# Eight transposes of an expert's extra rows moved from the body ahead into the expert's own branch

## The chip, the cores and the metric

The kernel runs on one core of a Trainium2 chip. The metric is device time in microseconds; the number used is the median of several executions. The profile is of one execution.

## The reference

A two-layer encoder trunk over 512 tokens of width 1024, all in fp32. Layer 0: RMSNorm, multi-head latent attention, then a dense SwiGLU. Layer 1: windowed grouped-query attention, then a mixture of experts in which each token goes to two of eight SwiGLU experts of hidden width 2048. The change touches the experts only:

```python
def swiglu(h, w_gate, w_up, w_down):
    return (jax.nn.silu(h @ w_gate) * (h @ w_up)) @ w_down

    top_val, top_idx = lax.top_k(logits, TOP_K)
    gates = jax.nn.softmax(top_val, axis=-1)
    ...
    for e in range(N_EXPERTS):
        y = y + combine[:, e:e + 1] * swiglu(t, w_gate[e], w_up[e], w_down[e])
```

The 1024 pairs of token and expert make 128 rows per expert on average; how many an expert gets depends on the data.

## The kernel before

Matrix products with 128 rows are done in three passes (`passes`, lines 559 to 561): operands are split into a high part, which ScalarE copies, and a low part, which VectorE makes by subtraction (`lo_part`, line 1386), and TensorE multiplies high by high, high by low, low by high. PSUM has eight banks of 128 x 512.

The expert stage is a loop over the eight experts on every engine. Each engine reads the expert's row count and takes one of two bodies (`by_count`): `FEWER` for an expert with more than 128 rows, `ONE` for one with at most 128. `FEWER` treats the first 128 rows as a tile and up to 32 further rows, "few" ones, apart: these are multiplied in plain fp32, straight from the raw weights (line 778 for gate and up, line 751 for down), against `f_xb` (`xT_few`), the transposed extra rows. Should an expert have more than 160 rows, later turns follow.

Rows are gathered by GpSimd from `hn_rows` into `XG[0]` (`rows_a`, the tile) and `XG[1]` (`rows_b`, the extra rows) by an indirect DMA. TensorE transposes them against the identity, eight 128 x 128 blocks (`unit_x`, line 681). For the tile, ScalarE and VectorE then make `xT_hi` and `xT_lo`; for the extra rows VectorE copies 32 columns of each block into `xT_few` with two copies (line 1556).

A body has 8 steps over the hidden width, 256 each. A step does the gate and up product of its slice (24 matmuls of 512 columns), the few-row gate and up product, and the down projection of the step before (12 matmuls, and few-row ones). Weights come in 1 MB loads issued by SyncE: `raw_gu` twice and `raw_down` once a step. In a `FEWER` body the load for step s+2 waits until the few-row product of step s has read the raw buffer.

The joint between two experts is software-pipelined. At the end of body e, TensorE transposes the next tile (`rows_a`), turns its last hidden product, and, unless e is the last, runs `first_gate_up` (the next expert's step 0 product of the tile, into bank 4), waits for the gather of `rows_b`, and does `few_x`: the eight transposes of the next expert's `rows_b` into banks 3 and 5. Then comes the last down projection of e, and then the loop's branch. VectorE does `first_step` there: low parts of step 1's weights (`lo_gu`) with the first hidden product (line 1564) ahead of the last of them, the two `few_x` copies right behind that hidden product, then two `lo_down`. Ahead of the loop both engines do the same for expert 0, and VectorE then also computes the gates with three small instructions (lines 1573 to 1575). As the next expert's kind isn't known in body e, every body and the part ahead of the loop transposes and copies 32 extra rows, whether the next expert has any or not.

Behind the branch, TensorE's step 0 in a `FEWER` body waits for `xlo_ev[1]` (the copies) and runs the few-row gate and up product; ScalarE takes half of it (`gu_few_half`), VectorE adds (`gu_few`, lines 1621 and 1622). Each instruction queue is in order.

Of the kernel before, what the change touches and what calls it, by code (L numbers as in the profile page):

```python
# [50 lines left out]
NE = 8  # L51
ED = 2048
FB = 256
FEW = 32
FFN_STEPS = FFN // FB
MOE_STEPS = ED // FB
# [6 lines left out]
def build_trunk(nc, a, out):  # L63
# [108 lines left out]
    f_xb = r("xT_few", [P, KD, FEW])  # L172
# [71 lines left out]
    with ctx:  # L244
        PS = ctx.enter_context(nc.psum_tensor("PS", [P, 8, 512], F32))
# [28 lines left out]
        xu_tr, xhi_ev, xlo_ev = ([sem(f"{n}{t}") for t in range(2)] for n in ("xu_tr", "xhi_ev", "xlo_ev"))  # L274
# [11 lines left out]
        xg_ready = [sem(f"xg_ready{i}") for i in range(2)]  # L286
# [9 lines left out]
        WIDE = (0, 1, 2, 3)  # L296
        X_BANKS = ((4, 5), (6, 7))
        MOE_BANKS = (4, 5, 6, 1)
        FEW_BANKS = (3, 5)


        HALVES = (slice(0, HD), slice(HD, P))
# [4 lines left out]
        U_MOE, S_MOE = 2, FFN_TOTAL  # L307
# [3 lines left out]
        def shares(kind, k):  # L311


            nt, few = kind
            return (k,) if nt == 1 and not few else (k // 2, k // 2)
# [219 lines left out]
        def _(pe):  # L535
# [140 lines left out]
            def unit_x(t, banks=None):  # L676

                for hf in range(2):
                    for k in range(4):
                        c = 4 * hf + k  # L680
                        last = pe.transpose(PS[:, (banks or X_BANKS[t])[hf], k * P:(k + 1) * P],  # L681
                                            XG[t][:, c * P:(c + 1) * P], IDN[:, :])
                    last.then_inc(xu_tr[t], 1)
# [8 lines left out]
                                  f_hg[0][:, k, :], f_lg[0][:, k, :], k == 0, k == KD - 1)  # L692
                last.then_inc(gu0_done, 1)

            def few_x(u):

                pe.wait_ge(xlo_ev[1], u * 2)
                unit_x(1, FEW_BANKS)

            def unit(u, s0, par0, n, kind, source, more, free, before_last, b_behind_a=False, chained=None, e=None):  # L700


                nt, few = kind
                two = shares(kind, 2)
                four = shares(kind, 4)
                if nt == 2:
                    source(1)
                    if b_behind_a:

                        pe.wait_ge(xlo_ev[0], u * 2 + 2)  # L710
                    unit_x(1)

                def to_columns(s, after_first=False):

                    for t in range(nt):

                        if after_first and t == 0:
                            pe.wait_ge(h0_ready, chained + 1)
                        else:
                            pe.wait_ge(h_ready, s * 4 + (1 if few else (t + 1) * four[0]))  # L720
                        for c in range(2):
                            last = pe.transpose(PS[:, 6 + t, c * P:(c + 1) * P], f_h[t][:, c * P:(c + 1) * P],  # L722
                                                IDN[:, :])
                            if after_first and c == 0 and kind == ONE:
                                last.then_inc(gu_done, 2)
                        last.then_inc(ht_tr, two[0])
# [59 lines left out]
                if chained is None:  # L786
                    to_columns(s0 + (n - 1))
                    before_last()
                else:

                    pe.wait_ge(h_ready, (s0 + (n - 1)) * 4 + (2 if few else 4))
                    before_last()
                    to_columns(s0 + (n - 1))
                    if few:
                        few_to_columns(s0 + (n - 1))
                    if nt == 1:
                        pe.reg_load(rows_next, CNT[0:1, bass.ds(e + 1, 1)])
                    with pe.If(e < NE - 1):
                        first_gate_up(u + 1, s0 + n)
                        if nt == 1:  # L800
                            pe.wait_ge(xg_ready[1], e * 16 + 32)
                            few_x(u + 1)
                down(s0 + (n - 1), (par0 + n - 1) % 2, False, True)

            def ffn_x():
# [8 lines left out]
            for u in range(2):  # L814
                def source(t, u=u):
                    pe.wait_ge(xn_ready, NT + 2 * u + t + 1)
# [172 lines left out]
            pe.wait_ge(xg_ready[0], 16)  # L989
            unit_x(0)  # L990
            first_gate_up(U_MOE, S_MOE)
            pe.wait_ge(xg_ready[1], 16)
            few_x(U_MOE)
            rows_next = pe.alloc_register("rows_next")
            pe.reg_load(rows_next, CNT[0:1, 0:1])
            with pe.Fori(0, NE) as e:
# [360 lines left out]
        def _(dve):  # L1357
# [122 lines left out]
            for h in range(HEADS):  # L1480
                for qt in range(NT):
                    i = NT * h + qt
# [54 lines left out]
            def unit_x_low(u, t, banks=None):  # L1537
                for hf in range(2):
                    dve.wait_ge(xhi_ev[t], u * 2 + (hf + 1))
                    k, tok = slice(4 * hf, 4 * hf + 4), slice(t * P, (t + 1) * P)  # L1540
                    lo_part(f_xl[:, k, tok], PS[:, (banks or X_BANKS[t])[hf], :].rearrange("p (k q) -> p k q", k=4),
                            f_xh[:, k, tok]).then_inc(xlo_ev[t], 1)
# [6 lines left out]
                    between()  # L1549
                lo_part(f_ld[par][:, 1, :], f_rd[par][:, 1, :], f_hd[par][:, 1, :]).then_inc(lo_d, 1)  # L1550

            def few_x(u):

                dve.wait_ge(xu_tr[1], u * 2 + 2)
                for hf in range(2):
                    dve.tensor_copy(f_xb[:, 4 * hf:4 * hf + 4, :],  # L1556
                                    PS[:, FEW_BANKS[hf], :].rearrange("p (k q) -> p k q", k=4)[:, :, 0:FEW])\
                        .then_inc(xlo_ev[1], 1)

            def first_step(i, s, behind_hidden=None):  # L1560

                def hidden():
                    dve.wait_ge(sg0_done, i + 1)
                    tt(f_h[0][:, :], f_sg[0][:, :], PS[:, 4, FB:2 * FB], ALU.mult).then_inc(h0_ready, 1)
                    if behind_hidden:
                        behind_hidden()

                if isinstance(i, int) and i == 0:

                    lo_gu(s + 1, 1, hidden, (1,))  # L1570
                    lo_down(s, 0)
                    dve.wait_ge(silu_set, 1)
                    link(ts(g_s1[:, :], g_e[:, :], 1.0, None, ALU.add))
                    link(dve.reciprocal(G12[:, 0:NT], g_s1[:, :]))
                    tt(G12[:, NT:2 * NT], g_e[:, :], G12[:, 0:NT], ALU.mult)
                else:
                    lo_gu(s + 1, 1, hidden)
                    lo_down(s, 0)

            def unit(u, s0, par0, n, kind, more, before_last, behind_x=None, chained=False):  # L1580
                nt, few = kind
# [3 lines left out]
                    dve.sem_inc(h_ready, 4)  # L1585
                if nt == 2:
                    unit_x_low(u, 1)
                if behind_x:
                    behind_x()

# [275 lines left out]
            lo_gu(S_MOE, 0, halves=(1,))  # L1866
            lo_gu(S_MOE + 1, 1, halves=(0,))
            unit_x_low(U_MOE, 0)
            first_step(0, S_MOE, lambda: few_x(U_MOE))

            def expert(e, turn, kind):
                u = e + (U_MOE + NE * turn)
                s0 = e * MOE_STEPS + (S_MOE + turn * NE * MOE_STEPS)
                unit(u, s0, 0, MOE_STEPS, kind, True, lambda: unit_x_low(u + 1, 0), chained=True)
                with dve.If(e < NE - 1):
                    first_step(e + (NE * turn + 1), s0 + MOE_STEPS, (lambda: few_x(u + 1)) if kind[0] == 1 else None)

            with dve.Fori(0, NE) as e:
                n = dve.value_load(CNT[0:1, bass.ds(e, 1)], min_val=0, max_val=CAP)
# [164 lines left out]
```

## Time and profile before

| | us |
|---|---|
| median of 3 runs | 1594.54 |
| the three runs | 1594.54, 1590.9, 1596.25 |
| the profiled execution, its own time | 1589.57 |
| its span in the profile | 1587.7 |

The profile lists instructions with start and length in microseconds from the span's start. PE is TensorE's matmuls, PEld its weight loads, DVE VectorE, ACT ScalarE, POOL GpSimd, SPq the issue of a DMA by SyncE. A bracket at the end of a timeline row gives the engine's idle time before it and what ended it; "issue" is idle time for which the profile shows no other engine. PEclk is the clock granted to TensorE as a share of 2.4 GHz. Matmuls overlap in the records: one of 512 columns is listed at 0.39 us, and the next starts 0.23 us later. An fp32 matmul or transpose of plain fp32 may leave more than one record. A row with x8 merges eight instructions.

### The profile page before, as it was taken

The page shows a single profiled execution, that of the slowest core. Times are in us where ns is not written, and L with a number is a line of the kernel's source. Part 1 is how long each engine was busy: PE and PEld are TensorE (multiplying, and loading weights), DVE is VectorE, ACT ScalarE, POOL GpSimd, SP SyncE. Part 2 cuts the span into 40 slices and gives each one's busy share as a digit, 9 for nine tenths or more (in the row PEclk, how much of TensorE's full clock was granted, in tenths as well). Part 3 has the DMA queues.
Part 4 walks back from the last instruction along what each step waited for, and adds up shares of the span by engine and source line. Part 5 has one row for each costly group of instructions (what it writes and reads, how often), then busy time and mean ns, then how long its engine had stood idle before and what let it go on. Part 6 is the DMA issues. An engine that isn't in the chain of part 4 may idle for free.

```text
span 1587.7 us, 22206 instructions
## 1 busy us (share of the span) xinstructions
PE 1474.9 (93%) x7770; PEld 1122.7 (71%) x7771; DVE 1041.2 (66%) x1615; ACT 859.9 (54%) x1379; POOL 44.1 (3%) x46
## 2 busy tenths in 40 slices
PE   6999999999999999979996999999999999999990
PEld 3677678888878888866555666676778788887660
DVE  3478746455565455566525776776779898897873
ACT  2455515443454434455533766666677777776662
POOL 1000000000000000000001001001010101000000
PEclk9999999999999999989986999999999999999995
DMA  6200145555355541110024767658789898896754
GB/s 250 80 0 1 48 191 183 201 185 198 120 219 189 202 170 60 54 57 1 1 96 155 304 242 278 241 235 312 279 330 423 330 402 362 344 419 265 286 199 187
DMA packets 54936, 321.36 MB, mean 202 GB/s; under 512 B 7776, under 2 KB 8672, under 8 KB 21088
## 3 DMA queue, kind: packets, MB, share of 16 engines
q1 hardware_dynamic: 50128, 307.54, 49.8%
q0 software_dynamic: 4752, 13.11, 2.2%
q8 instruction: 30, 0.49, 0.1%
q14 instruction: 26, 0.21, 0.0%
HBM read 312.24 MB, written 12.58 MB: 205 GB/s over the span
## 4 chain that ended last, share of the span: by engine, by line
PE 84%; DVE 6%; DMA 3%; ACT 3%; issue 2%; SPq 0%; ACTq 0%; DVEq 0%; POOLq 0%; POOL 0%
PE PS L559 21%; PE PS L561 21%; PE PS L560 21%; PE PS L904 4%; PE PS L778 3%; DMA raw_gu<-in_moe_gu 2%; PE PS L574 2%; PE PS L751 2%; PE PS L660 2%; PE PS L722 1%; DVE lo_gu L1386 1%; PE PS L888 1%; ACT hi_gu L1011 1%; PE PS L925 1%; PE PS L681 1%
## 5 line engine op out<-in xcount | busy, mean ns | idle before, releaser
L1386 DVE TENSOR_TENSOR lo_gu<-raw_gu,hi_gu 128x1024 fp32r<-128x1024 f32 x348 | 405.8, 1220 | 81.3 <-ACT hi_gu L1011 80.6
L1011 ACT ACTIVATE hi_gu<-raw_gu 128x1024 fp32r<-128x1024 f32 x348 | 343.2, 1054 | 40.2 <-DMA raw_gu<-in_moe_gu 33.7
L559 PE MATMUL PS<-hi_gu,xT_hi 128*128 128x512 f32 x864 | 346.9, 401 | 12.3 <-DVE lo_gu L1386 7.0
L561 PE MATMUL PS<-hi_gu,xT_lo 128*128 128x512 f32 x864 | 339.4, 393 | 0.0
L560 PE MATMUL PS<-lo_gu,xT_hi 128*128 128x512 f32 x864 | 339.0, 392 | 0.0
L1386 DVE TENSOR_TENSOR lo_down<-raw_down,hi_down 128x1024 fp32r<-128x1024 f32 x172 | 205.3, 1219 | 77.9 <-ACT hi_down L1011 77.8
L559 PEld LDWEIGHTS PS<-hi_gu,xT_hi 128*128 128x128 f32 x864 | 163.7, 189 | 47.1 <-DVE lo_gu L1386 8.0
L561 PEld LDWEIGHTS PS<-hi_gu,xT_lo 128*128 128x128 f32 x864 | 163.4, 189 | 35.6
L560 PEld LDWEIGHTS PS<-lo_gu,xT_hi 128*128 128x128 f32 x864 | 163.6, 189 | 32.0
L1011 ACT ACTIVATE hi_down<-raw_down 128x1024 fp32r<-128x1024 f32 x172 | 174.7, 1050 | 2.1 <-DMA raw_down<-in_moe_down 1.5
L559 PE MATMUL PS<-hi_down,hT_hi 128*128 128x512 f32 x432 | 172.7, 400 | 2.6 <-DVE hT_lo L1386 2.6
L560 PE MATMUL PS<-lo_down,hT_hi 128*128 128x512 f32 x432 | 169.2, 392 | 0.0
L561 PE MATMUL PS<-hi_down,hT_lo 128*128 128x512 f32 x432 | 168.5, 390 | 0.0
L1204 ACT ACTIVATE silu<-PS 128x256 f32<-128x256 f32 x100 | 38.3, 384 | 166.5 <-PE PS L561 166.4
L559 PEld LDWEIGHTS PS<-hi_down,hT_hi 128*128 128x128 f32 x432 | 81.0, 188 | 31.0 <-issue 11.5
L1011 ACT ACTIVATE hT_hi<-PS 128x256 fp32r<-128x256 f32 x108 | 39.4, 385 | 112.6 <-PE PS L722 111.0
L1617 DVE TENSOR_TENSOR hidden<-silu,PS 128x256 f32<-128x256 f32 x100 | 41.3, 414 | 83.8 <-ACT silu L1204 83.8
L561 PEld LDWEIGHTS PS<-hi_down,hT_lo 128*128 128x128 f32 x432 | 81.1, 188 | 17.7
L560 PEld LDWEIGHTS PS<-lo_down,hT_hi 128*128 128x128 f32 x432 | 81.1, 188 | 15.8
L1386 DVE TENSOR_TENSOR hT_lo<-PS,hT_hi 128x256 fp32r<-128x256 f32 x108 | 43.6, 420 | 34.0 <-ACT hT_hi L1011 33.1
L778 PE MATMUL PS<-raw_gu,xT_few 128*32 128x256 f32 x1024 | 61.9, 382 | 1.0 <-DVE xT_few L1556 0.6
L904 PE MATMUL PS<-swa_wo,swa_oT 128*128 128x512 f32 x128 | 58.3, 599 | 0.9 <-ACT swa_oT L1011 0.9
(241 smaller groups left out, 1813.3 us busy)
## 6 DMA issues: line engine op xcount, KB each, us to landing
raw_gu<-in_moe_gu SPq DMA_DIRECT2D x130, 1024.0 KB, 7.7
raw_down<-in_moe_down SPq DMA_DIRECT2D x64, 1024.0 KB, 8.1
raw_gu<-in_ffn_gu SPq DMA_DIRECT2D x44, 1024.0 KB, 5.0
raw_down<-in_ffn_down SPq DMA_DIRECT2D x22, 1024.0 KB, 4.8
w_qkv<-in_swa_w_qkv SPq DMA_DIRECT2D x6, 1024.0 KB, 8.5
swa_wo<-in_swa_w_o SPq DMA_DIRECT2D x2, 2048.0 KB, 8.4
y<-expert_rows SPq DMA_DIRECT2D x4, 1024.0 KB, 9.7
mla_wo<-in_mla_w_o SPq DMA_DIRECT2D x1, 3072.0 KB, 10.8
```

What stands on the lines that cost most here:

```text
L559: pe.matmul(dst, xh, wh, start=start, stop=False)
L560: pe.matmul(dst, xh, wl, start=False, stop=False)
L561: return pe.matmul(dst, xl, wh, start=False, stop=stop)
L574: last = pe.matmul(PS[:, 4 + t % 2, :], m_xT[:, k, t * P:(t + 1) * P], m_wd[:, k, 0:QR + KVR], start=k == 0, stop=k == KD - 1)
L660: last = pe.matmul(PS[:, 7, :], m_v[:, c, h * P:(h + 1) * P], m_pT[b][:, c, :], start=c == 0, stop=c == NT - 1)
L751: last = pe.matmul(PS[FEW * j:FEW * (j + 1), 2, 0:FB], f_hbT[:, c, :], f_rd[par][:, c, j * FB:(j + 1) * FB], start=first and c == 0, stop= ...
L778: last = pe.matmul(PS[FEW * j:FEW * (j + 1), 5, 0:FB], f_xb[:, 4 * hf + k, :], f_rg[par][hf][:, k, g * FB:(g + 1) * FB], start=k == 0, sto ...
L904: last = pe.matmul(PS[:, bank, :], s_o[:, c, r_, t * P:(t + 1) * P], s_wo[c][:, r_, n * 512:(n + 1) * 512], start=c == 0 and r_ == 0, stop ...
L1011: return act.activation(dst, src, ACT.Copy)
L1204: act.activation(f_sg[t][:, :], PS[:, 4 + t, 0:FB], ACT.Silu)\
L1386: return tt(dst, src, hi.bitcast(F32), ALU.subtract)
L1617: tt(f_h[t][:, :], f_sg[t][:, :], PS[:, 4 + t, FB:2 * FB], ALU.mult)\
```

## The change

`few_x` and its banks (3 and 5) are gone from both engines, in the loop's bodies and ahead of the loop. The transposes of `rows_b` now stand at the start of the `FEWER` body of the expert that they belong to, into banks 6 and 7, ahead of its step 0; VectorE's two copies stand at the start of its `FEWER` body. A `ONE` body does neither, and raises the two counters by hand, so that GpSimd's gathers and the later waits count on. The matmuls, their number and their operands stay as they are.

```diff
--- before.py
+++ after.py
@@ -296,7 +296,6 @@
         WIDE = (0, 1, 2, 3)
         X_BANKS = ((4, 5), (6, 7))
         MOE_BANKS = (4, 5, 6, 1)
-        FEW_BANKS = (3, 5)
 
 
         HALVES = (slice(0, HD), slice(HD, P))
@@ -692,23 +691,20 @@
                                   f_hg[0][:, k, :], f_lg[0][:, k, :], k == 0, k == KD - 1)
                 last.then_inc(gu0_done, 1)
 
-            def few_x(u):
-
-                pe.wait_ge(xlo_ev[1], u * 2)
-                unit_x(1, FEW_BANKS)
-
             def unit(u, s0, par0, n, kind, source, more, free, before_last, b_behind_a=False, chained=None, e=None):
 
 
                 nt, few = kind
                 two = shares(kind, 2)
                 four = shares(kind, 4)
-                if nt == 2:
+                if nt == 2 or few:
                     source(1)
                     if b_behind_a:
 
                         pe.wait_ge(xlo_ev[0], u * 2 + 2)
                     unit_x(1)
+                else:
+                    pe.sem_inc(xu_tr[1], 2)
 
                 def to_columns(s, after_first=False):
 
@@ -797,9 +793,6 @@
                         pe.reg_load(rows_next, CNT[0:1, bass.ds(e + 1, 1)])
                     with pe.If(e < NE - 1):
                         first_gate_up(u + 1, s0 + n)
-                        if nt == 1:
-                            pe.wait_ge(xg_ready[1], e * 16 + 32)
-                            few_x(u + 1)
                 down(s0 + (n - 1), (par0 + n - 1) % 2, False, True)
 
             def ffn_x():
@@ -989,8 +982,6 @@
             pe.wait_ge(xg_ready[0], 16)
             unit_x(0)
             first_gate_up(U_MOE, S_MOE)
-            pe.wait_ge(xg_ready[1], 16)
-            few_x(U_MOE)
             rows_next = pe.alloc_register("rows_next")
             pe.reg_load(rows_next, CNT[0:1, 0:1])
             with pe.Fori(0, NE) as e:
@@ -1549,21 +1540,11 @@
                     between()
                 lo_part(f_ld[par][:, 1, :], f_rd[par][:, 1, :], f_hd[par][:, 1, :]).then_inc(lo_d, 1)
 
-            def few_x(u):
-
-                dve.wait_ge(xu_tr[1], u * 2 + 2)
-                for hf in range(2):
-                    dve.tensor_copy(f_xb[:, 4 * hf:4 * hf + 4, :],
-                                    PS[:, FEW_BANKS[hf], :].rearrange("p (k q) -> p k q", k=4)[:, :, 0:FEW])\
-                        .then_inc(xlo_ev[1], 1)
-
-            def first_step(i, s, behind_hidden=None):
+            def first_step(i, s):
 
                 def hidden():
                     dve.wait_ge(sg0_done, i + 1)
                     tt(f_h[0][:, :], f_sg[0][:, :], PS[:, 4, FB:2 * FB], ALU.mult).then_inc(h0_ready, 1)
-                    if behind_hidden:
-                        behind_hidden()
 
                 if isinstance(i, int) and i == 0:
 
@@ -1585,6 +1566,14 @@
                     dve.sem_inc(h_ready, 4)
                 if nt == 2:
                     unit_x_low(u, 1)
+                elif few:
+                    dve.wait_ge(xu_tr[1], u * 2 + 2)
+                    for hf in range(2):
+                        dve.tensor_copy(f_xb[:, 4 * hf:4 * hf + 4, :],
+                                        PS[:, 6 + hf, :].rearrange("p (k q) -> p k q", k=4)[:, :, 0:FEW])\
+                            .then_inc(xlo_ev[1], 1)
+                else:
+                    dve.sem_inc(xlo_ev[1], 2)
                 if behind_x:
                     behind_x()
 
@@ -1866,14 +1855,14 @@
             lo_gu(S_MOE, 0, halves=(1,))
             lo_gu(S_MOE + 1, 1, halves=(0,))
             unit_x_low(U_MOE, 0)
-            first_step(0, S_MOE, lambda: few_x(U_MOE))
+            first_step(0, S_MOE)
 
             def expert(e, turn, kind):
                 u = e + (U_MOE + NE * turn)
                 s0 = e * MOE_STEPS + (S_MOE + turn * NE * MOE_STEPS)
                 unit(u, s0, 0, MOE_STEPS, kind, True, lambda: unit_x_low(u + 1, 0), chained=True)
                 with dve.If(e < NE - 1):
-                    first_step(e + (NE * turn + 1), s0 + MOE_STEPS, (lambda: few_x(u + 1)) if kind[0] == 1 else None)
+                    first_step(e + (NE * turn + 1), s0 + MOE_STEPS)
 
             with dve.Fori(0, NE) as e:
                 n = dve.value_load(CNT[0:1, bass.ds(e, 1)], min_val=0, max_val=CAP)
```

## Rows read from the trace of the kernel before

**Rows 1.** The page, parts 1 and 5: busy time, and one group of instructions.

```profile
PE 1474.9 (93%) x7770; PEld 1122.7 (71%) x7771; DVE 1041.2 (66%) x1615; ACT 859.9 (54%) x1379; POOL 44.1 (3%) x46
...
L778 PE MATMUL PS<-raw_gu,xT_few 128*32 128x256 f32 x1024 | 61.9, 382 | 1.0 <-DVE xT_few L1556 0.6
```

**Rows 2.** Stretches by expert (0 and 4): span, busy by engine, PEclk, DMA share, GB/s.

```profile
866.00:963.00 97.00, 94.31 (x697) 66.83 (x696) 74.59 (x103) 63.45 (x91) 0.94 (x1) 1.00 0.70 266
...
1238.70:1309.70 71.00, 69.62 (x323) 57.09 (x322) 63.02 (x68) 53.85 (x68) 5.75 (x4) 1.00 0.92 376
```

**Rows 3.** Timeline where expert 4 is entered: start, length, engine, line, operation, idle before.

```profile
1238.57 1.03 PE L681 MATMUL PS<-identity,rows_b 128*128 128x128 f32 x8
...
1239.36 0.48 PE L559 MATMUL PS<-hi_down,hT_hi 128*128 128x512 f32 x1
...
1242.58 1.09 ACT L1011 ACTIVATE gain_b<-PS 128x512 f32<-128x512 f32 x2 [1.53 <-PE PS L561]
...
1251.43 0.44 PE L722 MATMUL PS<-identity,hidden 128*128 128x128 f32 x2 [0.62 <-DVE hidden L1617]
```

**Rows 4.** Timeline where expert 0 is entered, all engines.

```profile
866.26 1.04 PE L681 MATMUL PS<-identity,rows_b 128*128 128x128 f32 x8
...
867.33 0.49 DVE L1556 COPY xT_few<-PS 128x128 f32<-128x128 f32 x2
...
867.87 1.93 PE L778 MATMUL PS<-raw_gu,xT_few 128*32 128x256 f32 x32 [0.58 <-DVE xT_few L1556]
...
868.87 2.36 DVE L1386 TENSOR_TENSOR lo_down<-raw_down,hi_down 128x1024 fp32r<-128x1024 f32 x2
...
871.55 0.16 DVE L1575 TENSOR_TENSOR gates<-e,gates 128x4 f32<-128x4 f32 x1
...
872.86 0.41 DVE L1621 TENSOR_TENSOR gu_few<-PS,gu_few_half 32x256 f32<-32x256 f32 x1 [1.15 <-issue]
...
883.66 0.50 PE L559 MATMUL PS<-hi_gu,xT_hi 128*128 128x512 f32 x1 [1.56 <-DVE lo_gu L1386]
```

**Rows 5.** Timeline where expert 1 is entered.

```profile
965.39 2.35 DVE L1386 TENSOR_TENSOR lo_down<-raw_down,hi_down 128x1024 fp32r<-128x1024 f32 x2
...
967.93 1.93 PE L778 MATMUL PS<-raw_gu,xT_few 128*32 128x256 f32 x32 [0.35 <-issue]
```

**Rows 6.** Timeline where expert 7 is entered.

```profile
1452.03 2.00 ACT L1011 ACTIVATE hi_down<-raw_down 128x1024 fp32r<-128x1024 f32 x2
...
1454.16 2.35 DVE L1386 TENSOR_TENSOR lo_down<-raw_down,hi_down 128x1024 fp32r<-128x1024 f32 x2
...
1455.29 1.93 PE L778 MATMUL PS<-raw_gu,xT_few 128*32 128x256 f32 x32
```

**Rows 7.** The chain that ended last, behind the entry to expert 7.

```profile
1455.36 1.91 PE PS L778 x32
...
1458.13 8.36 DMA raw_gu<-in_moe_gu
```

**Rows 8.** Timeline of TensorE alone, around 691 us and ahead of expert 0.

```profile
691.18 0.39 PE L871 MATMUL PS<-swa_kT_hi,swa_qT 128*128 128x256 f32 x1 [3.91 <-DVE swa_qT L1386]
...
856.26 1.94 PE L681 MATMUL PS<-identity,rows_a 128*128 128x128 f32 x8 [7.66 <-DMA rows_a<-hn_rows,slot_gather]
...
862.40 0.59 PE L561 MATMUL PS<-hi_gu,xT_lo 128*128 128x512 f32 x1
...
862.83 0.40 PE L559 MATMUL PS<-hi_gu,xT_hi 128*128 128x512 f32 x1
...
863.07 0.40 PE L560 MATMUL PS<-lo_gu,xT_hi 128*128 128x512 f32 x1
```

**Rows 9.** Stretches around the same two places, columns as in rows 2.

```profile
692.00:694.00 2.00, 0.78 (x6) 0.59 (x4) 1.08 (x5) 0.00 (x0) 0.00 (x0) 0.54 1.02 416
...
860.00:862.00 2.00, 2.00 (x7) 1.52 (x6) 0.69 (x1) 0.00 (x0) 0.00 (x0) 0.50 0.87 260
...
862.00:864.00 2.00, 2.00 (x9) 1.60 (x8) 0.00 (x0) 0.00 (x0) 0.00 (x0) 0.79 0.01 2
```

## The prediction

> **What bounds the kernel now.** I read the page's first part, then its costliest groups, the stretches expert by expert, and the timeline at the joint between experts. TensorE is busy 93% of the span [rows 1]. In the stretch of a one-tile expert it is busy 69.62 of 71.0 us, while VectorE has 63.02; in the first expert, which has extra rows, 94.31 of 97.0 us against 74.59 [rows 2]. So in the expert stage TensorE sets the time, work taken off its queue is worth its full length, and any stall put into it is paid unless a later wait swallows it. The group of line 778 has 1024 records [rows 1]; each fp32 matmul leaves two, and an expert with extra rows runs 16 matmuls in each of 8 steps, so 1024 / 256 = 4 experts have extra rows. By where these records lie they are experts 0, 1, 2 and 7; experts 3, 4, 5 and 6 have one tile. No later turn runs, so there are eight entries into an expert body, and the eight times eight transposes of rows_b are one set ahead of each.
>
> **What is removed: four entries into one-tile experts.** The transposes stand ahead of the last down projection. Where one-tile expert 4 is entered they start at 1238.57 and the next matmul at 1239.36 [rows 3]: 0.79 us of TensorE's queue. The two copies on VectorE (0.49 us together) go too, but VectorE isn't what TensorE needs next, so I count them at nothing. Does the 0.79 us survive? Behind the joint ScalarE waits for the last down projection, 1.53 us, before it copies the rows out [rows 3]; its work then, and the transfers that wait for that projection, all move up with it. The 0.62 us that TensorE waits later for VectorE's hidden product [rows 3] hangs on that same chain. Between 0.6 (part of it lost to that wait) and 1.2 us (the copies' 0.4 us count as well) I take 0.79: 4 x 0.79 = 3.2 us saved. The two semaphore increments that a one-tile body now does on PE and DVE are covered by work in flight.
>
> **What is moved: four entries into experts with extra rows.** The 0.79 us of transposes only change places. New is that the few-row gate-up (line 778) now stands right behind them in the queue and waits for the two copies, and that on VectorE the copies stand behind both lo_down subtractions and the loop's branch, where before they stood right behind the hidden product. TensorE can't pass that wait. The price is the delay of the first L778 matmul.
>
> Entry to expert 0. Now: transposes at 866.26, copies at 867.33, L778 at 867.87, after a wait of 0.58 us [rows 4]. So from the start of the transposes to L778 it takes 1.61 us with VectorE free. After the change VectorE first does lo_gu, lo_down (two, from 868.87 for 2.36 us) and the three small gate instructions, the last at 871.55, and then enters the loop: its first instruction behind it is gu_few at 872.86, 1.15 us after the last one ended, with no other engine to wait for [rows 4]. The copies take that place; a little earlier at most, since lo_down starts when ScalarE's hi_down is ready. They run 872.8 to 873.3, and L778 starts at 873.3 instead of 867.87: 5.4 us. Bounds: 5.0 if VectorE's 0.4 us ahead comes back, 5.6.
>
> Entries to experts 1 and 2. L778 starts at 967.93, 0.35 us of branch behind the last work [rows 5]. Without the transposes ahead, the body is entered 0.79 us earlier, at 967.14; plus 1.61 us gives 968.75. VectorE ends lo_down at 965.39 + 2.35 = 967.74 [rows 5], before the last transpose ends (968.2), and its sequencer can pass the branch while the second lo_down runs. So 0.8 us each. Bounds: 0.8, and 1.4 if VectorE's 1.15 us of loop entry is seen again behind 967.74 (967.74 + 1.15 + 0.49 = 969.4). I take 0.8, as in both entries the last instruction ahead of the branch is a long one: 1.6 us for two.
>
> Entry to expert 7, behind a one-tile expert with no few-row down projection to cover VectorE. L778 starts at 1455.29; lo_down ends at 1454.16 + 2.35 = 1456.51 [rows 6], set by hi_down on ScalarE (1452.03 + 2.00) and so not earlier. The copies run to 1457.0: 1.7 us. With loop entry exposed it is 2.8.
>
> Is such a stall given back? In expert 7 the chain that ended last goes from L778 straight to the issue of the next weights and their 8.36 us of transfer from 1458.13 [rows 7]: the load of step 2 waits for step 0's few-row matmuls, as these read the raw buffer. In expert 0 TensorE waits 1.56 us at step 2 for lo_gu [rows 4], the end of that chain. As chain and TensorE start together from L778, a delay of L778 moves both, and nothing is given back.
>
> **TensorE's clock in the 5.4 us stall.** TensorE stood idle for 3.91 us until 691.18 [rows 8], and in the next stretch, 692 to 694, the granted clock was 0.54 [rows 9], about the half level of 1.2 GHz. The stall at expert 0 is longer, so I expect the same fall. What it costs: ahead of that entry, at 0.50 [rows 9], eight transposes took 1.94 us where they take 1.04 in rows 4, and the nine matmuls until 862.83 started some 0.43 us apart instead of 0.23 [rows 8]; the clock rose between 862 and 864 [rows 9]: 0.9 + 1.8 = 2.7 us. But this is lost mostly in step 1, where the 1.56 us wait of step 2 gives back about 1.5. Net 1.2 us; bounds 0 (no fall) and 2.7 (nothing given back). At the other entries the stalls are under 2 us and I count nothing. The Trainium skill says in "TensorE: Matmul & The Clock Gate", Part 1, that half rate is the array's default and that idleness brings it back until the array has been busy again; by that rule the term is there and the sum is +6.8; with no fall it would be +5.6. The trace agrees with it at 691 us.
>
> **Sum.** 5.4 + 1.6 + 1.7 + 1.2 - 3.2 = +6.7 us. Against the profiled execution's own 1589.57 us (span 1587.7) that is 1596.3; that execution lay 5 us below the median of the runs shown, 1594.54, so against the median it is 1601.2; I say 1600.5, since the three runs reach further below their median than above it. The gathers and scatters on GpSimd are not moved in effect: in the queue each gather stands behind a scatter that waits for the copies out, which come behind the last down projection, and only the next expert needs its rows.
>
> **Rivals.** (a) *Forecast*: stalls at the four entries outweigh what is removed, +6.7; without the clock's fall +5.5. Chance 0.55.
> (b) *Not slower: the wait at step 2 swallows the stalls.* If the transfers of step 2 don't start late with L778, or land sooner than now, each of four entries gives back up to 1.5 us: 3.9 + 0 + 0 + 0.2 - 3.2 = +0.9, and with the savings at their upper bound of 1.2 each -0.7. So 1594 to 1595.5, no change. For it speaks that the wait is there; against it that the load is issued only after L778 [rows 7]. It decides from about 0.8 us given back per entry. Chance 0.30. To be faster by 0.3% it would need the stall at expert 0 to be absent, 0.05.
> (c) *Branches cost more.* VectorE's 1.15 us is exposed behind every branch, and the clock's loss is paid whole: 5.6 + 2.7 + 2 x 1.4 + 2.8 - 4 x 0.6 = +11.5, 1606. For it speaks the 1.15 us in expert 0, against it the 0.35 us of TensorE [rows 5]. Chance 0.10. The Trainium skill, "Runtime: NRT & Kernel Launch", Instruction fetch mechanics, says that a taken branch to code not yet fetched halts the engine until a transfer brings it; by that rule this rival is the likely one and the time some 1606. The 1.15 us in expert 0 may be such a halt; the 0.35 us of TensorE speaks against a large one at each entry.
>
> **How the numbers follow.** A measurement here can tell about 0.3%, 4.8 us, from no change. (a) lies at 5.5 to 6.7, just past it, and (c) beyond; (b) is within. Some of (a) may fall back under the bound, as its smaller sum is close to it. Slower 0.58, same 0.36, faster 0.06. The range goes from (b)'s low end, less some spread of the median (the three runs lie 5 us apart), 1592.5, to (c), 1606.
>
> **What would show it.** In the changed kernel's trace: only four sets of rows_b transposes, each behind the down projection; at expert 0 TensorE waiting some 5 us for xT_few with the granted clock at about half after it; 0.6 to 1 us at experts 1 and 2; about 1.3 us at expert 7 behind lo_down; one-tile experts 0.8 us shorter each; step 2's wait for lo_gu unchanged near 1.5 us. I'm wrong if VectorE reaches its copies at expert 0 before 871, or if the step-2 waits shrink by as much as the entries grow.

## The result and the profile after

| | before | after |
|---|---|---|
| median of 20 runs, us | 1591.71 | 1595.63 |
| ratio after / before, 95% interval | | 1.0022 (1.0011 to 1.0032) |
| profiled execution, us | 1589.57 | 1596.71 |
| its span, us | 1587.7 | 1594.9 |

The change makes the kernel slower by 0.22%, 3.5 us (the medians are 3.9 us apart): less than half a per cent, and under the 0.3% that the prediction set as its bound for "slower", so in its terms "no change", to which it gave 0.36. The forecast was +6.7 us, and 1600.5 us in all; of the 4.9 us that this total is too high, 2.8 are the median of three runs, 1594.54, where twenty give 1591.71. The two profiled spans differ by 7.2 us, twice as much as the runs do. That gap is what had to be explained. One of the 20 runs after took 2176.05 us at a granted clock of 0.65, and one of `copies_moved` below 1822.71 at 0.79; ratios use only the others.

The page of the kernel after, parts 1 and 5; the second row answers to the one in [rows 1]:

```profile
PE 1476.0 (93%) x7738; PEld 1123.1 (70%) x7739; DVE 1040.3 (65%) x1607; ACT 859.6 (54%) x1379; POOL 45.0 (3%) x46
...
L774 PE MATMUL PS<-raw_gu,xT_few 128*32 128x256 f32 x1024 | 63.5, 390 | 8.7 <-DVE xT_few L1572 8.7
```

TensorE has 32 instructions fewer (four sets of eight transposes), and now waits 8.7 us in total for `xT_few`, where it waited 0.6. The entry to expert 0, which answers to [rows 4]:

```profile
865.61 1.03 PE L680 MATMUL PS<-identity,rows_b 128*128 128x128 f32 x8
...
870.79 0.16 DVE L1556 TENSOR_TENSOR gates<-e,gates 128x4 f32<-128x4 f32 x1
872.08 0.49 DVE L1572 COPY xT_few<-PS 128x128 f32<-128x128 f32 x2 [1.13 <-issue]
872.63 3.52 PE L774 MATMUL PS<-raw_gu,xT_few 128*32 128x256 f32 x32 [5.99 <-DVE xT_few L1572]
...
876.48 0.96 SPq L405 DMA_DIRECT2D raw_gu<-in_moe_gu  x2
...
881.47 2.00 ACT L1002 ACTIVATE hi_gu<-raw_gu 128x1024 fp32r<-128x1024 f32 x2 [2.68 <-DMA raw_gu<-in_moe_gu]
...
889.53 0.50 PE L558 MATMUL PS<-hi_gu,xT_hi 128*128 128x512 f32 x1 [1.09 <-DVE lo_gu L1377]
```

From the start of the transposes to the few-row matmuls it is 7.02 us, 5.41 more than the 1.61 of [rows 4]; the step was forecast at 5.4. The few-row matmuls take 3.52 us instead of 1.93: the clock fell in the stall, as the stretches (columns as in [rows 2]) show:

```profile
868.00:870.00 2.00, 0.00 (x0) 0.00 (x0) 1.89 (x2) 0.08 (x1) 0.58 (x1) 0.77 0.31 74
870.00:872.00 2.00, 0.00 (x0) 0.00 (x0) 0.89 (x4) 0.00 (x0) 0.00 (x0) 0.50 0.51 188
872.00:874.00 2.00, 1.37 (x16) 0.69 (x20) 0.49 (x2) 0.00 (x0) 0.00 (x0) 0.50 0.00 0
874.00:876.00 2.00, 2.00 (x24) 0.70 (x16) 0.00 (x0) 0.00 (x0) 0.00 (x0) 0.52 0.00 0
876.00:878.00 2.00, 2.00 (x14) 1.62 (x11) 0.83 (x2) 0.79 (x3) 0.00 (x0) 1.00 0.41 66
```

The same stretches show one more thing that mattered later: from 872 to 876 no transfer runs at all. What ran until 872 is a gather, of the extra rows of expert 1. GpSimd issues it when the transposes of expert 0's extra rows are done. First the kernel before, where the load for step 2 follows 2.55 us behind it, then the kernel after, where it follows 9.57 us behind (876.48 above):

```profile
867.57 0.94 POOL L1941 DMA_INDIRECT rows_b<-hn_rows,slot_gather  x1 [8.15 <-PE PS L681]
...
870.12 1.12 SPq L406 DMA_DIRECT2D raw_gu<-in_moe_gu  x2
...
866.91 1.67 POOL L1930 DMA_INDIRECT rows_b<-hn_rows,slot_gather  x1 [8.27 <-PE PS L680]
```

The entries to experts 1 and 7, from the timeline, which answer to [rows 5] and [rows 6]:

```profile
974.38 1.93 PE L774 MATMUL PS<-raw_gu,xT_few 128*32 128x256 f32 x32 [0.58 <-DVE xT_few L1572]
...
1458.57 2.36 DVE L1377 TENSOR_TENSOR lo_down<-raw_down,hi_down 128x1024 fp32r<-128x1024 f32 x2 [0.34 <-ACT hi_down L1002]
...
1460.84 0.48 DVE L1572 COPY xT_few<-PS 128x128 f32<-128x128 f32 x2
1461.38 1.93 PE L774 MATMUL PS<-raw_gu,xT_few 128*32 128x256 f32 x32 [1.57 <-DVE xT_few L1572]
```

At expert 7 the copies follow lo_down without a gap, and only then do the few-row matmuls start. A one-tile expert of the kernel after, as a stretch, against the 71.0 us of [rows 2]:

```profile
1246.00:1316.10 70.10, 68.72 (x313) 56.31 (x313) 62.66 (x66) 53.71 (x68) 3.95 (x4) 1.00 0.93 381
```

To compare executions, each expert is measured from the start of ScalarE's first silu (which waits for `first_gate_up`) to that of the next; the last one to the start of the copy-out (`gain_b`). Worked out from the timelines, in us, with an asterisk where the granted clock fell to 0.5 at step 2 of that expert (and (*) for the fall at the entry):

```
                     e0       e1       e2       e3     e4     e5     e6     e7
before               96.52   102.67*  100.16    72.96  71.00  70.97  71.01   99.03
before_p1            99.76*  100.47   101.54*   72.94  71.00  71.01  70.98  102.39*
before_p2           100.26*  102.24*  100.20    72.99  71.00  71.00  70.97   98.96
before_p3           100.16*  102.06*  100.03    72.96  71.00  70.98  70.99   99.32
before_p4            97.08   102.46*  101.71*   72.94  70.99  70.99  70.99  100.75
mean of five         98.76   101.98   100.73    72.96  71.00  70.99  70.99  100.09
after               103.09(*)102.58*  102.52*   72.04  70.10  70.07  70.05  101.51
after_again         103.05(*)102.51*  102.25*   72.05  70.10  70.06  70.06  101.62
mean difference      +4.31    +0.57    +1.66    -0.91  -0.90  -0.92  -0.93   +1.48
```

The differences add up to +4.4 us over the eight experts, near the 3.5 us of the runs. In the experts the kernel after looks the same in both profiles. The kernel before doesn't, and its first profile, the only one at hand for the forecast, was the best of five: its experts add up to 684.3 us, the mean is 687.5. Ahead of the experts executions differ too: expert 0's first silu starts at 865.80 in one profile after and at 869.71 in the other, so whole spans can't be compared to a few us.

There is one more fall that the asterisks leave out. Near the end of expert 7 TensorE waits for `hT_lo`, the low part of the transposed hidden product, and the wait is 2.60 us in all five profiles before and both after. Behind it the clock fell in `before_p1`, `before_p4` and both profiles after, and in the other three not; from there to the copy-out it is 5.5 to 5.7 us with the fall and 4.2 without. A row of each kind, `after` and `before_p2`:

```profile
1552.25 0.80 PE L558 MATMUL PS<-hi_down,hT_hi 128*128 128x512 f32 x1 [2.60 <-DVE hT_lo L1377]
...
1548.85 0.50 PE L559 MATMUL PS<-hi_down,hT_hi 128*128 128x512 f32 x1 [2.60 <-DVE hT_lo L1386]
```

### The profile page after: what moved, and what is told of

Its sections match the earlier page's. It is cut to its first block, busy times and chain, and to the rows that moved or that the text cites. A ratio compares the mean times of both kernels' runs of the same rounds, so it can differ in the third digit from the quotient of the medians.

```text
span 1594.9 us, 22139 instructions
## 1 busy us (share of the span) xinstructions
PE 1476.0 (93%) x7738; PEld 1123.1 (70%) x7739; DVE 1040.3 (65%) x1607; ACT 859.6 (54%) x1379; POOL 45.0 (3%) x46
## 4 chain that ended last, share of the span: by engine, by line
PE 84%; DVE 7%; ACT 3%; DMA 3%; issue 3%; ACTq 0%; DVEq 0%; SPq 0%; POOLq 0%; POOL 0%
PE PS L558 21%; PE PS L560 20%; PE PS L559 20%; PE PS L897 4%; PE PS L774 3%; PE PS L573 2%; PE PS L747 2%; PE PS L659 2%; DVE lo_gu L1377 1%; PE PS L718 1%; DMA raw_gu<-in_moe_gu 1%; ACT hi_gu L1002 1%; PE PS L881 1%; PE PS L918 1%; PE PS L864 1%
```

## The experiments

**The changed kernel again.** No edit.

> The changed kernel once more, unaltered, for a second profile. Theory (the forecast's mechanism holds in every execution): expert 0 again 6.5 us longer, experts 3 to 6 0.9 us shorter each, expert 7 2.5 us longer, and timed +3 to +7 us over the kernel before. Rival (part of the profiled +7.1 us belongs to that one execution, for instance whether TensorE's clock falls in the stall): some of these differences vanish in the second profile.

Measured: 1.0024 (1.0011 to 1.0038), 1596.58 us against 1591.98. Its experts lie within 0.3 us of the first profile's, so in the experts the changed kernel's part of the difference is firm, and the rival, as far as it was about this kernel, falls.

**The gates moved out of the way.** The four lines with the gates in `first_step` go, and stand ahead of the first `unit_x_low`:

```diff
             lo_gu(S_MOE + 1, 1, halves=(0,))
+            dve.wait_ge(silu_set, 1)
+            link(ts(g_s1[:, :], g_e[:, :], 1.0, None, ALU.add))
+            link(dve.reciprocal(G12[:, 0:NT], g_s1[:, :]))
+            tt(G12[:, NT:2 * NT], g_e[:, :], G12[:, 0:NT], ALU.mult)
             unit_x_low(U_MOE, 0)
```

> The changed kernel with VectorE's three gate instructions moved ahead of the first tile's low part, where VectorE is idle for 3.9 us. Nothing is left out. Theory (loop entry is exposed at expert 0 because the last instruction ahead of it is short): the 0.56 us of gates and the 1.13 us behind them leave the path, TensorE's wait for xT_few at expert 0 falls from 6.0 to about 4.2 us, 1.7 to 2 us less than the changed kernel in the profile. Rival (every entry of the loop costs VectorE 1.1 us, whatever is ahead): only 0.6 us less, with 1.1 us of issue between lo_down and the copies.

Measured: 1.0005 (0.9991 to 1.0018), 1591.91 us. The timeline at the entry to expert 0:

```profile
870.77 0.48 DVE L1568 COPY xT_few<-PS 128x128 f32<-128x128 f32 x2
871.31 3.64 PE L774 MATMUL PS<-raw_gu,xT_few 128*32 128x256 f32 x32 [4.28 <-DVE xT_few L1568]
```

The wait is 4.28 us instead of 5.99, and the 1.13 us of issue is gone with the gates: behind two lo_down of 1.2 us the copies follow without a gap, behind a 0.16 us instruction they don't. That is the theory. Expert 0 is 101.84 us, 1.25 less than in the kernel after; the rest of the gain in the runs, 1.0022 to 1.0005, isn't clear of noise, as the two intervals overlap.

**Matmuls to hold the clock.**

```diff
             first_gate_up(U_MOE, S_MOE)
+            for i in range(20):
+                pe.matmul(PS[:, 3, :], f_xh[:, i % KD, 0:P], f_hg[0][:, i % KD, :], start=i == 0, stop=i == 19)
```

> The changed kernel with 20 matmuls of 512 columns, of no use, into an idle bank behind the first gate and up product ahead of the loop, so that TensorE works through most of the stall at expert 0. It computes more than is needed, and the output is the same. Theory (the clock falls in the stall and costs about 1.6 us): the 32 few-row matmuls take 1.93 us again and not 3.52, the granted clock stays at 1.00, expert 0 is 1.5 us shorter than in the changed kernel, all else as there. Rival (the clock is no term, or the loss is swallowed by the wait at step 2): few-row matmuls short again but expert 0 as long as in the changed kernel.

Measured: 1.0015 (1.0001 to 1.0029), 1593.63 us. The entry to expert 0:

```profile
872.14 1.93 PE L774 MATMUL PS<-raw_gu,xT_few 128*32 128x256 f32 x32 [1.46 <-DVE xT_few L1574]
```

The matmuls start as late as in the kernel after (6.83 us behind the silu in both) and take 1.93 us again, and expert 0 is 101.69 us, 1.4 less: the forecast's net price of the fall, 1.2 us, was near. The gain in the runs, 1.0022 to 1.0015, lies inside the intervals; the price of the fall rests on the profile.

**Only the removal.** In the kernel before, on TensorE alone:

```diff
                         if nt == 1:
-                            pe.wait_ge(xg_ready[1], e * 16 + 32)
-                            few_x(u + 1)
+                            with pe.If(pe.snap(rows_next, min_val=0, max_val=CAP) > P):
+                                pe.wait_ge(xg_ready[1], e * 16 + 32)
+                                few_x(u + 1)
+                            with pe.Else():
+                                pe.sem_inc(xu_tr[1], 2)
```

> The kernel before, with one edit on TensorE: at the end of a body it looks at the next expert's row count, and does the eight transposes only if that expert has extra rows; otherwise it raises the counter by hand. VectorE copies as before, stale columns for a one-tile expert, which are never read. So the removal at four entries without the move at the other four. Theory (0.8 to 0.9 us saved per one-tile entry, stalls come from the move alone): no stall at experts 0, 1, 2 and 7, -0.9 us at each of four entries, less up to 0.3 us for the extra branch: 1.5 to 3.6 us faster than the kernel before. Rival (a branch in TensorE's queue costs more than the transposes): no faster, with idle time ahead of the last down projection.

Measured: 0.9991 (0.9978 to 1.0004), 1590.06 us against 1591.98. Experts 3 to 6 are 72.07, 70.09, 70.11 and 70.08 us, 0.9 less each, and the entries to 1, 2 and 7 as in the kernel before: the branch costs nothing that shows. VectorE's copies still run at these four entries, so the 0.9 us is the transposes' alone. In the runs the gain, 1.9 us by the medians, isn't clear of noise: the interval holds 1. But expert 0 was 100.22 us long, 3.7 more than in the profile of the kernel before, where nothing had been edited. Its timeline had a wait of 1.56 us for `hT_few`, the transposed hidden product of the extra rows, and one of 2.04 us for lo_gu, and then matmuls at half rate. This row made me doubt the first profile.

**The copies moved alone.**

```diff
-            first_step(0, S_MOE, lambda: few_x(U_MOE))
+            first_step(0, S_MOE)
...
                 if nt == 2:
                     unit_x_low(u, 1)
+                elif few:
+                    few_x(u)
+                else:
+                    dve.sem_inc(xlo_ev[1], 2)
```

(and no `few_x` behind the hidden product in the loop either).

> One part of the change alone: VectorE's two copies behind the branch, as in the changed kernel, but TensorE's transposes where they were, in every predecessor's body. Nothing is left out. Theory (the stalls come from the copies' place in VectorE's queue): TensorE waits 5 us at the entry to expert 0 with its clock fallen, about 1.7 at expert 7, 0.4 or less at experts 1 and 2 (there it was TensorE's own transposes that were late, not VectorE), and nothing is saved at experts 3 to 6: 5 to 9 us slower than the kernel before. Rival (the stalls come from the transposes behind the branch): little difference from the kernel before.

Measured: 1.0084 (1.0057 to 1.0111), 1605.36 us, from five runs. TensorE's waits for `xT_few` at experts 0, 1 and 7, from the timeline:

```profile
874.63 3.62 PE L778 MATMUL PS<-raw_gu,xT_few 128*32 128x256 f32 x32 [5.99 <-DVE xT_few L1556]
...
976.00 1.93 PE L778 MATMUL PS<-raw_gu,xT_few 128*32 128x256 f32 x32 [0.52 <-DVE xT_few L1556]
...
1467.98 1.93 PE L778 MATMUL PS<-raw_gu,xT_few 128*32 128x256 f32 x32 [1.52 <-DVE xT_few L1556]
```

So the stalls at experts 0 and 7 do come from the copies' place on VectorE, with the same 5.99 us and nearly the same 1.57. At experts 1 and 2 the wait, 0.52, is more than the 0.4 expected at most, and the few-row matmuls start 5.12 and 5.13 us behind the silu, between the kernels before and after (4.9 and 5.5, 4.6 and 5.3): there copies and transposes both have a part. The time is above the 5 to 9 us expected; experts 0 to 7 of its profile are 10.0 us above the mean of five, and what remains up to the measured 13 us is within the interval and stays open.

**Matmuls in the wait at step 2**, in three kernels, behind `down` in `step`:

```diff
+                    if few and which == 1:
+                        for i in range(6):
+                            pe.matmul(PS[:, 3, :], f_xh[:, i, 0:P], f_xh[:, i % 4:i % 4 + 4, 0:P], start=i == 0, stop=i == 5)
```

> The kernel before, with six matmuls of 512 columns of no use put behind the down projection of step 1 in a body with extra rows, into an idle bank, where TensorE otherwise waits 1.5 to 2 us for step 2's weights. It computes more than is needed, and the output is the same. What is seen so far: TensorE's granted clock falls to 0.5 for some 3.4 us at step 2 of experts 0, 1 or 2, in one execution at expert 1 only (kernel before), in another at 0 and 1 (the kernel with the branch on the next count), and expert 0 is then 100.2 us long instead of 96.5. Theory (the wait at step 2 lets the clock fall in a part of the executions, and that is what the median of the kernel before pays and its profile did not show): no fall at step 2 of any expert, 1 to 4 us less than the kernel before when timed. Rival (falls come from elsewhere, or cost nothing): falls at step 2 as before, or the same time within 1 us.

Measured: 0.9983 (0.9969 to 0.9997), 1589.03 us. No fall at step 2 of any expert, as the theory had it; experts 1 and 2 take 100.53 and 100.05 us. Expert 0 is 98.43, not 96.5: something beside the clock makes it long.

> The same six matmuls in the changed kernel. Theory: the fall in the stall at the entry to expert 0 stays (few-row matmuls 3.5 us), those at step 2 of experts 1 and 2 go; expert 1 about 101 and expert 2 about 100.8 us. With step 2's falls gone from both kernels their timed difference comes near what the entries add up to, +5 to +6 us (entry to expert 0 with its fall +6.6, experts 1 and 2 +0.6 each, 7 +2.5, 3 to 6 -3.7), and so more than the +3.5 to +4 us measured between the unfilled ones. Rival (the falls are equally frequent and dear in both kernels): the difference stays at +3.5 to +4.

Measured: 1.0015 (0.9996 to 1.0034), 1593.09 us; experts 0 to 2 are 103.41, 101.05 and 100.65. Against fill_before experts 1 and 2 are longer by 0.52 and 0.60, the clean price of the two entries. The difference between the filled kernels is 4.1 us by the medians and 5.1 by the ratios: between theory and rival, and the intervals overlap with both. Inconclusive. The theory took +6.6 us at expert 0 from the first profile; between these two kernels it is 4.98.

> The kernel that transposes extra rows ahead only where TensorE sees that the next expert has some, with the same six matmuls. It computes more than is needed, and the output is the same. Theory: both gains add, -3.6 us from one-tile entries and -1 to -4 from the clock, so 3 to 7 us faster than the kernel before. Rival: no better than either alone, 2 us.

Measured: 0.9963 (0.9947 to 0.9978), 1585.48 us. The two gains add: it is 3.55 us faster than fill_before by the medians, where the four one-tile entries should give 3.6.

**The kernel before, four more profiles.** No edit.

> The kernel before, unaltered, for another profile. Theory (its first profile is no typical execution: the clock didn't fall in expert 0, the transfers there came early): expert 0 in this and the next three profiles is mostly 98 to 100.5 us long, with a fall of the clock at step 2 or a wait of 1 us or more for hT_few, against 96.5 in the first and 103.1 in both profiles of the changed kernel. Rival: 96.5 again in all four, and the profiled difference of 7 us is the true one.

> As before_p1: experts 0, 1 and 2 together between 299.3 and 304 us by where the clock falls; the changed kernel's two profiles have 308.2 and 307.8.

> As before_p1. Experts 3 to 6 at 72.96, 71.00, 70.97 and 71.01 within 0.05 us, since nothing there depends on the clock's fall.

> As before_p1. If the theory holds, the mean of experts 0 to 2 over the five profiles is 2 to 4 us above that of the first profile.

Measured: 1592.64, 1591.83, 1592.73 and 1591.61 us, one run each. The table above has the experts. Experts 0 to 2 add up to 301.8, 302.7, 302.3 and 301.3 us against 299.35 in the first profile; the mean of the five is 301.5, 2.1 above the first. Experts 3 to 6 repeat within 0.05 us. Three of the four have expert 0 at about 100 us, as expected; `before_p4`, at 97.08 and with neither the fall nor the wait for `hT_few`, lies nearer to the first. Expert 0 of before_p2, timeline and one stretch:

```profile
869.07 1.04 SPq L406 DMA_DIRECT2D raw_gu<-in_moe_gu  x2
...
876.66 2.01 ACT L1011 ACTIVATE hi_gu<-raw_gu 128x1024 fp32r<-128x1024 f32 x2 [3.09 <-DMA raw_gu<-in_moe_gu]
...
881.25 1.07 PE L751 MATMUL PS<-raw_down,hT_few 128*32 128x256 f32 x16 [1.61 <-DVE hT_few L1599]
...
884.72 0.50 PE L559 MATMUL PS<-hi_gu,xT_hi 128*128 128x512 f32 x1 [2.03 <-DVE lo_gu L1386]
```

```profile
886.00:888.00 2.00, 2.00 (x6) 1.57 (x5) 1.97 (x4) 1.58 (x3) 0.00 (x0) 0.50 0.72 299
```

Two things happen here that the first profile lacked. The load for step 2 is there 7.59 us after its issue (first profile 5.48; the others 7.08, 7.49 and 6.04), and TensorE waits 1.61 + 2.03 us instead of 1.56; and the clock then falls. In the kernel after that load takes 4.99 us (876.48 to 881.47 above), in its second profile 5.07.

**Holding the gather back.** On GpSimd, in `experts`:

```diff
                 for k in range(NE * turn, NE * turn + NE):
+                    if k == 0:
+                        pool.wait_ge(down_done, S_MOE + 4)
```

> The kernel before, with GpSimd holding expert 1's two gathers (0.5 MB each) back until two down projections of expert 0 are done, instead of starting them at the entry to expert 0. Nothing is left out. Seen so far: in the kernel before, expert 0's load for step 2 lands 5.5, 6.0, 7.1, 7.5 and 7.6 us after its issue in five profiles; in the changed kernel, where it is issued 7 us later, 5.0 and 5.1. Theory (it shares the DMA engines with the gather started just ahead of it, and the stall in the changed kernel lets the gather pass): it lands within 5.5 us, no wait for hT_few, expert 0 is 96.5 to 97.5 us long, 1 to 2 us less in the median. Rival (it lands late for the other weight loads around it): 7 us and 98 to 100 as before, no gain.

Measured: 0.9982 (0.9969 to 0.9995), 1589.62 us against 1592.21. Its timeline in expert 0:

```profile
868.86 0.97 SPq L406 DMA_DIRECT2D raw_gu<-in_moe_gu  x2
...
873.77 2.00 ACT L1011 ACTIVATE hi_gu<-raw_gu 128x1024 fp32r<-128x1024 f32 x2 [0.41 <-DMA raw_gu<-in_moe_gu]
...
881.83 0.50 PE L559 MATMUL PS<-hi_gu,xT_hi 128*128 128x512 f32 x1 [1.00 <-DVE lo_gu L1386]
```

4.91 us from issue to use, no wait for `hT_few`, no fall of the clock in expert 0, which is 95.95 us long, 2.8 less than the mean of five. The medians differ by 2.6 us, more than the 1 to 2 expected. The edit holds back both gathers for expert 1, but the one of its tile was issued at 858.47 in the kernel before, 11.7 us ahead of the load, so it is the one of the extra rows that counts. The other kernel with the gathers held, late_fill_known, has 4.94 us again; the three that enter expert 0 as the kernel before does (next_known, fill_before, fill_known) have 7.57, 7.43 and 7.01. So it was the gather. Why its price differs from one execution to the next, 5.5 to 7.6 us, stays open.

> The fastest kernel so far (extra rows transposed ahead only when the next expert has some, and six matmuls of no use in the wait at step 2) with expert 1's gathers held back as well. It computes more than is needed, and the output is the same. Theory: expert 0 near 96.8 us instead of 98.1, 1 to 1.5 us faster than without, 0.4% or more faster than the kernel before. Rival: no change from fill_known's ratio of 0.9963.

Measured: 0.9944 (0.9932 to 0.9957), 1584.26 us against 1592.21: the lowest ratio, with expert 0 at 96.18 us, where fill_known has 98.12; the intervals of the two overlap. The extra matmuls of no use stay within what was a wait: TensorE's wait for lo_gu at step 2 of expert 1 is 0.57 us instead of 2.03.

## Why the prediction was wrong

The stalls came where they were forecast, and with nearly the forecast lengths. What failed is the next step, that "nothing is given back". The positions below are measured from the silu at which an expert starts, means of five profiles before and two after, in us:

```
                                         e0      e1      e2      e7
few-row matmuls of step 0, before       1.41    4.89    4.61    3.54
the same, after                         6.83    5.49    5.28    5.12
later by (forecast 5.4, 0.8, 0.8, 1.7)  5.41    0.60    0.67    1.59
first matmul of step 2, before         18.46   21.36   20.74   19.37
the same, after                        23.73   21.62   21.47   20.40
later by                                5.27    0.26    0.73    1.03
```

- *Removed, four entries into one-tile experts, 3.2 us*: 3.7, 0.92 each. The transposes cost a little more than the 0.79 us between their start and the next matmul's; the bound of 1.2 held, and the copies were rightly counted at nothing (next_known).
- *Entry to expert 0, 5.4 us*: 5.41, with the same 1.13 us behind the gates.
- *Experts 1 and 2, 0.8 each*: 0.60 and 0.67. The table's 0.57 and 1.66 hold falls of the clock besides, which both profiles after have in both experts, and five before in four and two cases.
- *Expert 7, 1.7*: 1.59. The table's 1.48 holds falls besides: the one near its end, in both profiles after and two of five before, and one at step 2 in `before_p1`.
- *The clock, 1.2 net*: it fell as said, and taking the fall away (clock_fill) gave 1.4 back in expert 0. As a difference between the kernels the term was wrong: the kernel before pays a fall in the same expert, two steps on, in three of five profiles, and the kernel after in neither.
- *"A delay of L778 moves both, and nothing is given back"*: this is the step that failed. At expert 0 the stall and its fall are 5.4 + 1.4 us, and only 5.27 of them are left at step 2: 1.5 came back. At expert 1 it is 0.3, at expert 7 0.6, at expert 2 nothing: 2.4 in all. In the one profile that the forecast was read from, little could come back at expert 0: from the few-row matmuls to step 2 it is 15.79 us there, 17.05 in the mean of five, and 15.50 in clock_fill, where no fall is in the way. At expert 0 the load for step 2 is issued later, as said, but then comes sooner, 5.0 us instead of 5.5 to 7.6. The prediction said that the gathers "are not moved in effect", as each stands behind a scatter. No scatter is ahead of this one: it goes out 1.3 us after the transposes start, in both kernels, and the load moved away from it. In the kernel after it has passed in the stall (no transfer from 872 to 876). That the gather is what makes the load late is shown in the kernel before (late_gather); that its passing is what makes it early in the kernel after is read from the timeline. What came back at experts 1 and 7 has no experiment.

With the fall that isn't paid twice, 1.0 us, expert 0 costs 5.4 + 1.4 - 1.5 - 1.0 = 4.3 us more on average and not 6.6. Rival (b) had named it, "or land sooner than now", with 0.30. That rival has up to 1.5 us for each of four entries, which came true at expert 0 alone; the mean is 0.6, and the result lies between (b)'s +0.9 and (a)'s 5.5.

All entries together, at step 2: 5.27 + 0.26 + 0.73 + 1.03 - 3.66 = +3.6 us, against 3.5 in the runs. The profiles' 4.4 hold 0.7 more, net, from falls that one kernel has and the other hasn't: 1.0 less at expert 0, 1.7 more at experts 1, 2 and 7. gates_early and clock_fill enter experts 1 and 7 as the kernel after does and have no fall in either, so part of this is the chance of two profiles; how much isn't shown.

Under the expert 0 term stands a mistake of reading: the baseline of 96.52 us was one profile, the best of five. Against that profile the forecast, +6.7, is near what the changed kernel's profile shows, +7.2, and that is partly luck: experts 2 and 7 are 2.4 and 2.5 us longer there, not 0.8 and 1.7, by falls that weren't forecast, and expert 1 is no longer, as it has its fall in both. Against the runs the forecast is nearly twice too much. (The prediction's two sums for its clock rule, +6.8 and +5.6, are 0.1 above its own terms, 6.7 and 5.5.)

Rival (c), branches that cost more, fell: behind long instructions none of the entries shows a gap on VectorE, and gates_early removed the only one, 1.13 us. The Trainium skill's rule on taken branches ("Runtime: NRT & Kernel Launch", Instruction fetch mechanics) says that such a branch can halt an engine for a transfer; if it did here, it cost 1.13 us at most, and nothing behind 2.4 us of work. The Trainium skill's page "TensorE: Matmul & The Clock Gate" says in Part 1 that the moment at which the array comes up to the full rate varies from run to run. Here the fall varies as well: it is at step 2 of expert 1 in four of five executions of one kernel and in the fifth not.

## What to carry to other kernels

Moving work behind the branch that knows whether it's needed saves it where it isn't, but turns it into latency where it is; if the count is known ahead, ask for it in the predecessor's body (next_known) and keep the cover; the clearest gain of it in time is fill_known against fill_before, 3.55 us. Before a forecast of a few us, look in the profile for waits of a few us on TensorE and for transfers that share the DMA engines, profile the kernel more than once, and count that stage as a spread, not as the number of one execution. A stall isn't only a loss: what it lets pass can come back in the next wait, 1.5 us of 6.8 at expert 0.

## What the runs showed of the hardware

A wait of 1.7 to 2.0 us for lo_gu at step 2, in otherwise dense work, had a fall of the granted clock to 0.5 (1.2 GHz) behind it in 21 of 32 cases in all profiles here, and waits of equal length, 2.03 us, had it or not. Near the end of expert 7 the wait was 2.60 us in all sixteen profiles, and the fall came in nine. An expert with the fall is 1.3 to 2.2 us longer (expert 1: 102.1 to 102.7 against 100.5; expert 2: 101.5 and 101.7 against 100.0 to 100.2, in the kernel before). Six matmuls without use in the wait at step 2 took the fall away there, in all four profiles that have them. And a gather of 0.5 MB, issued 2.5 us ahead of two 1 MB loads, made the first of them usable 5.5 to 7.6 us after its issue instead of 4.9.
